# An MoE kernel whose eighth expert matrix no longer waits for the first gather of tokens

## The chip, the cores and the metric

The kernel runs on one core of a Trainium2 chip. The metric is the device time of one execution in microseconds. The profile is of one such execution; its times count from the first instruction.

## What is computed

Two blocks on 512 tokens of width 1024, in float32. The first is attention and a SwiGLU, the second a convolution and state-space mixer and then a mixture of experts. The change lies in the last part:

```python
def _hier_moe(xt, w_grp, b_grp, w_er, b_er, w1, w3, w2):
    ...                       # a group for each token, then two of the eight experts in the group
    xb = xt[buf_tok].reshape(n_blocks, MOE_BLOCK, d)

    def expert_block(args):
        xblk, e = args
        hdn = jax.nn.silu(xblk @ w1[e]) * (xblk @ w3[e])
        return hdn @ w2[e]

    yb = lax.map(expert_block, (xb, blk_e)).reshape(n_rows, d)
    return jnp.zeros_like(xt).at[buf_tok].add(yb * buf_w[:, None])
```

There are 64 experts, each with w1 and w3 of 1024x512 and w2 of 512x1024, 2 MB each: 192 matrices, 384 MB.

## The kernel before

Five engines run programs of their own, written out by hand, that wait on semaphores. Each expert is given a block of 64 token places, and all 192 matrices are loaded, whatever the router chose.

**The stream of matrices.** SyncE issues their loads in the order in which TensorE uses them (`use_order`): w1 and w3 of expert 0, of expert 1 and of expert 2, then w2 of expert 0, w1 and w3 of expert 3, w2 of expert 1, and so on. Counted from one, the sixth matrix is w3 of expert 2, the seventh w2 of expert 0, the eighth and ninth w1 and w3 of expert 3. In the code their `i` is 5, 6, 7 and 8. They go round nine buffers of 2 MB (`ring9`), some in `ring`, some in `arena`, so the names `ring<-in_w` and `arena<-in_w` in the profile are the same kind of load. From the tenth on, each waits until TensorE has used the matrix nine places earlier: the tenth and eleventh for expert 0's `mh` (the product with its w1 and w3). The first nine wait for what stands in their buffers: the first two for the last weights of the mixer, the third to fifth for the tile `so 7`, the fifth also for `m_hi`, the sixth to ninth for `mo 7`, the last tile of the mixer's output. The eighth has one wait more, `xg0`, the landing of the first gather (L3098); the ninth stands behind it in the queue.

**The tokens.** Beside this, ScalarE scales the normed tokens in four pieces of 128 (L1972), and sends each piece to DRAM (`n2_d`, printed as `n_d`) in its own queue (L1975, semaphores `n2d0` and `n2d1`). GpSimd waits for all four, and for the routing lists, and then gathers the rows of two experts with each indirect DMA (L2978): `rows(0)` signals `xg0`, `rows(1)` signals `xg1`. TensorE transposes what a gather brought (L1399) and multiplies with w1 and w3 (L1412, L1414); `silu`, the product and w2 follow (L1422, L1433), and GpSimd scatters the result to `y_d` (L2985). While TensorE has nothing to do in the routing it runs filler matmuls on constants (L878). The third gather waits until TensorE has transposed the first. When the experts are through, the results are gathered back by token and normed, and written out.

Of the kernel before, what the change touches and what calls it, by code (L numbers as in the profile page):

```python
# [533 lines left out]
def build_program(nc, a):  # L534
    with ExitStack() as ctx:
# [44 lines left out]
        def cols(x, a_):  # L580
            return x.rearrange("p (a b) -> p a b", a=a_)
# [180 lines left out]
        def released(i):  # L762

            if i in last_gran:
                out = [(sem["gr_lo"], last_gran[i] + 1)]
                for c, ld in enumerate((0, 1)):
                    if i == ld:
                        out.append((ps("km", c).full, ps("km", c).n + 1))
                for c, g in enumerate((9, 13)):
                    if i == grans[g][0]:  # L770
                        out.append((ps("vm", c).full, ps("vm", c).n + 1))
                return out
            n = [n for n, (ld, _) in ada_load.items() if ld == i][0]
            return [(sem["adv"], n + 1)]
# [26 lines left out]
        def matrix(*key):  # L801
            i = turn_of[key]
            ap, s = ring9[i % 9]
            return ap, s, before9[i % 9] + 16 * (i // 9 + 1)
# [2215 lines left out]
        def sp(e):  # L3020
# [64 lines left out]
            for i, (what, ex) in enumerate(use_order):  # L3085
                ap, s, _ = matrix(what, ex)
                if i < 2:
                    for rs, value in released(len(loads) - 2 + i):
                        w.wait_ge(rs, value)
                elif i < 9:  # L3090

                    u = ps("so" if i < 5 else "mo", 7)
                    w.wait_ge(u.full, u.n + 1)
                    if i == 4:
                        w.wait_ge(sem["m_hi"], 8)
                    if i == 7:

                        w.wait_ge(sem["xg0"], 16)  # L3098
                else:
                    kind, old = use_order[i - 9]  # L3100
                    u = ps("my" if kind == "w2" else "mh", old)
                    w.wait_ge(u.full, u.n + 1)
                src = a[what][ex].rearrange("(p k) n -> p k n", p=128)
                e.dma_start(cols(ap, 4 if what == "w2" else 8), src).then_inc(s, 16)
# [26 lines left out]

        block = ctx.enter_context(nc.Block())
        block.sync(sp)
        block.tensor(pe)
        block.scalar(act)
# [100 lines left out]
```

## Time and profile before

| | |
|---|---|
| time, median of 3 runs | 2436.85 us (2434.67 to 2438.25) |
| the profiled execution | 2434.93 us, its span 2433.1 us |
| TensorE matmul busy | 2265.1 us, 93% of the span |
| granted TensorE clock, mean | 0.969 |
| DMA, mean over the span | 246 GB/s |
| queue of SyncE (q1) | 564.39 MB, 59.4% of 16 engines' span |
| queue of ScalarE (q10) | 24.22 MB, 2.6% |
| queue of GpSimd (q0) | 8.46 MB, 1.1% |

The busy time of TensorE contains the fillers and the time in which a matmul stands in the pipeline, so 93% doesn't say that TensorE sets the end. The mean of 246 GB/s is one over unlike parts: the page's slices and the windows show them apart. "Landing" is the time from an issue to the semaphore of the DMA, with all that stands before it in the queues.

### The profile page before, as it was taken

The page shows a single profiled execution, that of the slowest core. Times are in us where ns is not written, and L with a number is a line of the kernel's source. Part 1 is how long each engine was busy: PE and PEld are TensorE (multiplying, and loading weights), DVE is VectorE, ACT ScalarE, POOL GpSimd, SP SyncE. Part 2 cuts the span into 40 slices and gives each one's busy share as a digit, 9 for nine tenths or more (in the row PEclk, how much of TensorE's full clock was granted, in tenths as well). Part 3 has the DMA queues.
Part 4 walks back from the last instruction along what each step waited for, and adds up shares of the span by engine and source line. Part 5 has one row for each costly group of instructions (what it writes and reads, how often), then busy time and mean ns, then how long its engine had stood idle before and what let it go on. Part 6 is the DMA issues. An engine that isn't in the chain of part 4 may idle for free.

```text
span 2433.1 us, 26164 instructions
## 1 busy us (share of the span) xinstructions
PE 2265.1 (93%) x10564; PEld 1411.8 (58%) x10564; DVE 1050.2 (43%) x1733; ACT 730.1 (30%) x1168; POOL 775.7 (32%) x489
## 2 busy tenths in 40 slices
PE   8999999999999999999999999888888888898884
PEld 6676578888887787777777873332322332232321
DVE  5566644443456999646675233111111111111113
ACT  4435643222233332557674231000000000000001
POOL 3335655554554443433236511111111111011000
PEclk9999999999999999999999999999899999999897
DMA  4231233634535243243345269999999999999996
GB/s 156 94 111 66 97 136 108 208 124 163 198 121 139 72 102 108 75 169 116 132 156 204 104 261 416 424 425 424 425 424 425 426 426 426 426 425 426 427 426 253
DMA packets 174984, 598.74 MB, mean 246 GB/s; under 512 B 18050, under 2 KB 96898, under 8 KB 149136
## 3 DMA queue, kind: packets, MB, share of 16 engines
q1 hardware_dynamic: 155568, 564.39, 59.4%
q10 hardware_dynamic: 8704, 24.22, 2.6%
q0 software_dynamic: 10592, 8.46, 1.1%
q8 instruction: 84, 1.38, 0.2%
q14 instruction: 36, 0.29, 0.0%
HBM read 593.19 MB, written 28.97 MB: 256 GB/s over the span
## 4 chain that ended last, share of the span: by engine, by line
PE 54%; DMA 29%; DVE 11%; ACT 3%; POOL 1%; issue 1%; SPq 0%; ACTq 0%; DVEq 0%; POOLq 0%
DMA arena<-in_w 18%; PE ps L851 11%; PE ps L853 10%; PE ps L852 10%; DMA ring<-in_w 9%; PE ps L1414 7%; DVE ps L2440 5%; PE ps L1412 2%; PE ps L1433 1%; PE ps L1095 1%; PE ps L1005 1%; PE ps L950 1%; PE ps L1071 1%; PE ps L1007 1%; PE ps L1006 1%
## 5 line engine op out<-in xcount | busy, mean ns | idle before, releaser
L2880 POOL TENSOR_TENSOR ring_r<-ring,ring_r 128x1024 fp32r<-128x1024 f32 (+2 forms) x215 | 513.1, 2393 | 655.2 <-ACT ring_r L1513 655.2
L851 PE MATMUL ps<-r,ring_r 128*128 128x512 f32 x1512 | 606.8, 401 | 4.0 <-POOL ring_r L2880 1.8
L853 PE MATMUL ps<-r,ring_r 128*128 128x512 f32 x1512 | 591.5, 391 | 0.0
L852 PE MATMUL ps<-r,ring_r 128*128 128x512 f32 x1512 | 591.1, 391 | 0.0
L1524 ACT ACTIVATE arena<-ps 128x512 f32<-128x512 f32 (+4 forms) x200 | 150.5, 761 | 1046.2 <-PE ps L1414 853.1
L1414 PE MATMUL ps<-arena 128*64 128x512 f32 x672 | 327.6, 645 | 67.2 <-DMA arena<-in_w 67.0
L1412 PE MATMUL ps<-arena 128*64 128x512 f32 x672 | 332.6, 645 | 0.0
L1513 ACT ACTIVATE ring_r<-ring 128x1024 fp32r<-128x1024 f32 x220 | 222.8, 1015 | 348.5 <-PE ps L853 191.8
L851 PEld LDWEIGHTS ps<-r,ring_r 128*128 128x128 f32 x1512 | 283.6, 188 | 75.3 <-issue 10.2
L2985 POOL DMA_INDIRECT y_d<-arena,cbm x64 | 63.7, 995 | 812.7 <-DVE arena L2834 558.9
L852 PEld LDWEIGHTS ps<-r,ring_r 128*128 128x128 f32 x1512 | 283.6, 188 | 64.6 <-issue 6.0
L853 PEld LDWEIGHTS ps<-r,ring_r 128*128 128x128 f32 x1512 | 283.3, 187 | 62.2
L2826 DVE TENSOR_TENSOR arena<-arena,ps 128x256 f32<-128x256 f32 x64 | 27.0, 421 | 613.1 <-ACT arena L1988 613.1
L1414 PEld LDWEIGHTS ps<-arena 128*64 128x64 f32 x672 | 95.7, 148 | 246.2 <-issue 151.4
L1414 PE MATMUL ps<-ring,arena 128*64 128x512 f32 x352 | 172.5, 648 | 35.8 <-DMA ring<-in_w 35.8
L1412 PE MATMUL ps<-ring,arena 128*64 128x512 f32 x352 | 175.6, 649 | 0.0
L1433 PE MATMUL ps<-ring,arena 128*64 128x512 f32 x672 | 153.5, 599 | 0.0
L2440 DVE SCALAR_TENSOR_TENSOR ps<-arena,params_sb,ps 128x512 f32<-128x512 f32 x232 | 153.1, 748 | 0.0
L1414 PEld LDWEIGHTS ps<-ring,arena 128*64 128x64 f32 x352 | 50.5, 149 | 131.0 <-issue 80.6
L1412 PEld LDWEIGHTS ps<-arena 128*64 128x64 f32 x672 | 94.6, 148 | 54.1 <-issue 52.5
L2834 DVE TENSOR_TENSOR arena<-ps,scr 128x512 f32<-128x512 f32 x64 | 44.3, 691 | 172.4 <-PE ps L1433 166.5
L1433 PEld LDWEIGHTS ps<-ring,arena 128*64 128x64 f32 x672 | 44.5, 136 | 79.0 <-issue 79.0
(372 smaller groups left out, 2539.6 us busy)
## 6 DMA issues: line engine op xcount, KB each, us to landing
arena<-in_w SPq DMA_DIRECT2D x106, 2048.0 KB, 34.9
ring<-in_w SPq DMA_DIRECT2D x86, 2048.0 KB, 36.7
ring<-in_w_ada SPq DMA_DIRECT2D x12, 2048.0 KB, 7.8
ring<-in_ffn_w_in SPq DMA_DIRECT2D x22, 1024.0 KB, 7.5
ring<-in_w_in SPq DMA_DIRECT2D x40, 512.0 KB, 6.2
ring<-in_w_in SPq DMA_DIRECT2D x8, 2048.0 KB, 9.1
ring<-in_fox_w_in SPq DMA_DIRECT2D x7, 2048.0 KB, 8.3
arena<-acs_d SPq DMA_DIRECT2D x16, 512.0 KB, 3.5
```

What stands on the lines that cost most here:

```text
L851: e.matmul(out, wh[:, k, :], X.hi[:, k0 + k, :], start=first and k == 0, stop=False)
L852: e.matmul(out, wh[:, k, :], X.lo[:, k0 + k, :], start=False, stop=False)
L853: m = e.matmul(out, wl[:, k, :], X.hi[:, k0 + k, :], start=False, stop=last and k == nk - 1)
L1412: e.matmul(u.ap[0:64], x, cols(w1, 8)[:, k, :], start=k == 0, stop=k == 7)
L1414: m = e.matmul(u.ap[64:128], x, cols(w3, 8)[:, k, :], start=k == 0, stop=k == 7)
L1433: m = e.matmul(u.ap[64 * hh:64 * hh + 64], HT[ex % 2][:, k, :], cols(w2, 4)[:, k, 512 * hh:512 * hh + 512], start=k == 0, stop=k == 3)
L1513: e.activation(GH[t], raw, ACT.Copy).then_inc(sem["gr_hi"], 1)
L1524: return e.activation(dst, u.ap if src is None else src, func, **how).then_inc(u.free, 1)
L2440: m = e.scalar_tensor_tensor(acc if i < 30 else cv[:, nt, :], u_rows[:, nt, i:i + T], PR[:, w0:w0 + 1], acc, ALU.mult, ALU.add)
L2834: e.tensor_tensor(YO[ex % 2], u.ap, G2, ALU.mult).then_inc(u.free, 1)
L2880: e.tensor_tensor(GL[t], grans[t][1], GH[t].bitcast(F32), ALU.subtract).then_inc(sem["gr_lo"], 1)
L2985: e.indirect_dma_start(a["y_d"], bass.IndirectOffsetOnAxis(ap=YROW[:, ex:ex + 1], axis=0), YO[ex % 2], None, bounds_check=4 * T - 1, oob_i ...
```

## The change

The condition for the additional wait is moved from `i == 7` to `i == 8`:

```diff
@@ -3093,7 +3093,7 @@
                     w.wait_ge(u.full, u.n + 1)
                     if i == 4:
                         w.wait_ge(sem["m_hi"], 8)
-                    if i == 7:
+                    if i == 8:
 
                         w.wait_ge(sem["xg0"], 16)
                 else:
```

In SyncE's queue, at the place between the fifth matrix and the twelfth, the rows are those of the program with what each waits for (`full3` is the tile `mo 7`, `full4` expert 0's `mh`):

```order
 L3104 DMA ring<-in_w 128x4096 [waits full3]
 L3104 DMA ring<-in_w 128x4096
+L3104 DMA arena<-in_w 128x4096
 L3104 DMA arena<-in_w 128x4096 [waits xg0]
-L3104 DMA arena<-in_w 128x4096
 L3104 DMA ring<-in_w 128x4096 [waits full4]
 L3104 DMA ring<-in_w 128x4096
```

The wait moved from the eighth matrix to the ninth. No load changed its place in the order, and the other four engines have the same instructions and waits.

On GpSimd the gathers stand at the place where the four writes to DRAM and the lists are waited for, in both kernels alike:

```order
208 L2978 DMA arena<-n_d,cbm 128x1024 [waits full3,full5,full4,full2,n2d1,n2d0,list]
209 L2978 DMA arena<-n_d,cbm 128x1024
210 L2978 DMA arena<-n_d,cbm 128x1024 [waits full1]
211 L2978 DMA arena<-n_d,cbm 128x1024 [waits full3]
```

Nothing moved here; the first of these rows is the one whose landing SyncE waits for.

## Rows read from the trace of the kernel before

**Rows 1.** The page: DMA in 40 slices, and issues (KB, us to landing).
```profile
DMA  4231233634535243243345269999999999999996
GB/s 156 94 111 66 97 136 108 208 124 163 198 121 139 72 102 108 75 169 116 132 156 204 104 261 416 424 425 424 425 424 425 426 426 426 426 425 426 427 426 253
...
arena<-in_w SPq DMA_DIRECT2D x106, 2048.0 KB, 34.9
```

**Rows 2.** Windows: stretch, length, each engine's busy us, clock, DMA share, GB/s.
```profile
1447.00:1459.00 12.00, 9.66 (x105) 7.18 (x105) 5.40 (x19) 3.95 (x5) 2.71 (x3) 0.93 0.51 179
1460.00:1480.00 20.00, 20.00 (x98) 7.19 (x98) 12.16 (x54) 3.83 (x4) 0.98 (x1) 0.98 1.01 419
```

**Rows 3.** Chain of waits (start, us, what): its first and last matrix load.
```profile
1506.65 28.62 DMA arena<-in_w
...
2363.45 37.00 DMA arena<-in_w
```

**Rows 4.** Timeline of SyncE's queue: start, us of issuing, line, number of loads.
```profile
1409.75 0.34 SPq L3104 DMA_DIRECT2D ring<-in_w  x1
...
1433.27 0.80 SPq L3104 DMA_DIRECT2D ring<-in_w  x2
1456.45 0.80 SPq L3104 DMA_DIRECT2D arena<-in_w  x2
1467.40 0.80 SPq L3104 DMA_DIRECT2D ring<-in_w  x2
```

**Rows 5.** Chain of waits from the last write of tokens to expert 0.
```profile
1449.65 2.72 DMA n_d<-arena
...
1453.38 1.12 POOL arena L2978
...
1454.80 3.06 DMA arena<-n_d,cbm
...
1461.35 0.43 PE ps L1412
```

**Rows 6.** Landings: second matrix, third and fourth (1411); sixth and seventh (1433).
```profile
arena<-in_w SPq DMA_DIRECT2D x1, 2048.0 KB, 13.2
...
L3104 SPq DMA_DIRECT2D arena<-in_w x2: 432/608/783, 1410.6 to 1411.1; - x2
...
DMA to landing us min/median/max: 17.6/19.8/22.0
...
DMA to landing us min/median/max: 7.9/10.9/13.9
```

**Rows 7.** Landings: write issued after 1442, write after 1449, final_g after 1476.
```profile
n_d<-arena ACTq DMA_DIRECT2D x1, 512.0 KB, 6.5
...
n_d<-arena ACTq DMA_DIRECT2D x1, 512.0 KB, 2.7
...
arena<-in_final_g ACTq DMA_DIRECT2D x1, 512.0 KB, 17.1
```

**Rows 8.** Landings: issues of 1456, issues of 1467, the gather of 1458.
```profile
DMA to landing us min/median/max: 8.5/11.1/13.6
...
DMA to landing us min/median/max: 9.7/12.5/15.3
...
arena<-n_d,cbm POOLq DMA_INDIRECT x1, 10.6
```

**Rows 9.** Timeline of TensorE at its stall, and windows (the clock after five engines).
```profile
1456.48 1.17 PE L1399 MATMUL ps<-consts_sb,arena 128*128 128x128 f32 x8 [2.08 <-DMA arena<-n_d,cbm]
...
1458.00:1459.00 1.00, 1.00 (x5) 1.00 (x6) 1.00 (x4) 0.00 (x0) 0.58 (x1) 0.50 0.74 246
1460.00:1461.00 1.00, 1.00 (x4) 0.28 (x4) 0.86 (x5) 0.00 (x0) 0.35 (x1) 0.61 1.03 410
1563.00:1566.00 3.00, 0.00 (x0) 0.00 (x0) 0.00 (x0) 0.00 (x0) 1.99 (x2) 1.00 0.97 415
1567.00:1570.00 3.00, 3.00 (x10) 0.94 (x8) 0.00 (x0) 0.00 (x0) 0.00 (x0) 0.50 1.00 418
```

## The prediction

> **What bounds the kernel now.** I read the page's slices first. From the 25th of the 40 on, that is from about 1460 us (a slice is 60.8 us), the core's DMA stands at 9 tenths in all but the last, near 425 GB/s, which is the part in which the 64 experts run [rows 1]. The windows give its start more closely: share 1.01 from 1460 to 1480 and only 0.51 from 1447 to 1459 [rows 2]. So in this part the time is that of a stream of 192 matrices. The last of them is issued at 2363.45 and lands 37.00 us later, at 2400.45, and what follows it (the last product and the output, to 2433.1) hangs on it [rows 3]. The chain waits for a matrix for the first time with one that is issued at 1506.65 and lands 28.62 us later [rows 3]. The end moves only if the continuous stretch of the stream starts earlier or later; what the stream does before is free, and TensorE's waits in it are a result of it.
>
> Where does the continuous stretch start? L3104's issues stand in SyncE's queue: one at 1409.75 with three right behind it, two at 1433.27, two at 1456.45 (these waited for the first gather), two at 1467.40, when expert 0's first two matrices have been used [rows 4]. The chain of waits shows what sets 1456.45: ACT writes the token rows in four pieces of 512 KB, the last issued at 1449.65 and landed 2.72 us later (1452.37); GpSimd issues the first gather at 1453.38 and the second at 1454.80, which lands 3.06 us later (1457.86); transposes follow, and then expert 0's matmuls [rows 5]. In this part the last wait is that for a write, not for a matrix.
>
> **The change part by part.** One issue, the eighth matrix (w1 of expert 3), no longer waits for the first gather. It follows the sixth and seventh, which are issued 0.4 us apart, so it goes out at about 1434.1 instead of 1456.45. The ninth alone now carries the wait. Nothing else is queued in between on SyncE, so the change adds no instruction. TensorE wants that matrix after three experts, some 50 us before the first wait for a matrix in the chain, so its earlier landing is worth nothing by itself. Two costs remain: what it does to the four writes, and what the stream makes of one matrix less behind the gather.
>
> _First, the writes._ A matrix in a backlog costs 4.9 us: of the four issued from 1409.75, the third lands 17.6 us after 1410.6 (1428.2) and the fourth 22.0 us after 1411.1 (1433.1) [rows 6]. Four writes of 512 KB are as many bytes as one matrix. So three matrices and four writes should end as the four-matrix burst did, 23.3 us after the first issue: 1433.27 + 23.3 = 1456.6. The same sum for before, two matrices and four writes, is 18.4 us (1428.2 - 1409.75), 1451.7; the trace has 1452.37, 0.7 later, since the last write comes too late to keep the engines full. So the last write can be later by 4.9 - 0.7 = **4.2 us**, if it is what ends last. It is late at all only if the writes get less than their share beside the matrices. The first write, issued at 1442.2 while the seventh matrix was still coming (landed 1433.6 + 13.9 = 1447.5), took 6.5 us; the last, alone, took 2.7 [rows 7, 6]. Its own transfer is 0.5 MB at 425 GB/s, 1.2 us, so sharing in equal bytes would have given 2.7 + 1.2 = 3.9. The 512 KB load of final_g beside a full stream took 17.1 us [rows 7], 14.4 over the 2.7. So a small transfer beside matrices gets far less than half, and writes two to four will stand behind the eighth matrix. The delay lies between 0 (writes served first) and 4.9; I take 4.2, the value of the byte sum, which the 6.5 and the 17.1 both stand nearest to.
>
> The Trainium skill bears on this and speaks against the change: DMA: Bandwidth & Descriptors, section Queues, rings and completion order, says that each DMA engine takes turns between its queues by packets, not by bytes. By that rule rows of 4 KB lose against rows of 16 KB, and the delay is the 4.2 us; by equal bytes it would be 1.2. The 6.5 us of the first write agree with the rule.
>
> _What the delay passes on._ The gather is next in the chain with 1.0 us between the write's landing and GpSimd's issue [rows 5], so GpSimd, the transposes and expert 0 all come 4.2 us later: gathers at 1457.6, ninth matrix at 1460.7, expert 0 behind that, and the tenth and eleventh matrices, whose buffers expert 0 frees, at 1467.40 + 4.2 = 1471.6. The ninth has landed by then: 1460.7 + 8.5 = 1469.2 [rows 8].
>
> _Second, the stream._ Before, the tenth matrix was issued into the rest of the ninth (issued 1456.85, landed 13.6 us later, 1470.4) and took 9.7 us, to 1477.1 [rows 8]. After, it finds an empty queue. The sixth did so and took 7.9 us [rows 6] (the ninth's neighbour, with the gathers beside it, took 8.5, which would make the sum 0.6 more). That gives 1471.6 + 7.9 = 1479.5, **2.4 us later**. The eleventh: 1467.8 + 15.3 = 1483.1 before; after, with the 13.2 of a second one of a burst [rows 6], 1472.0 + 13.2 = 1485.2, 2.1 later. The third gather was issued at 1458.4 and took 10.6 us [rows 8], so it and the fourth lay in the stream until the tenth was under way; now they are through earlier. I estimate that at 0.3 us. Sum: 4.2 - 1.9 - 0.3 = **+2.0 us**. From there on the stream is full as before (a median of 34.9 us to landing [rows 1] against 4.9 for one matrix), so the 2.0 reach the end unchanged. In words: the change takes one matrix (4.9 us) out of the stream behind the gather, but the place that it leaves isn't filled, because the tenth matrix needs a buffer that TensorE frees only at 1467.40; what was saved before the gather becomes idle DMA behind it, and the delay of the writes comes on top.
>
> The profiled execution took 2434.93 us for a span of 2433.1, 1.92 below the median of the three runs; against its own time the sum gives 2436.9, and against the median 2436.85 + 2.0 = **2438.9 us**.
>
> **The rivals.**
> - _The writes hold their own._ With sharing in equal bytes the last write lands 1.2 us later, with first place for the writes 0. The sum is then 1.2 - 2.2 = -1.0 us down to 0 - 2.2 = -2.2 us (1.9 + 0.3 being the 2.2): 2434.7 to 2435.9. For it: the last write is issued 2.5 us after the third and so meets the end of the eighth matrix only. Against it: 6.5 us for the first.
> - _The stream moves up by a whole matrix_, -4.9 us, 2431.9. It would need the tenth matrix to be issued without regard to expert 0. Its wait is in the code, and the issue at 1467.40 sits at the end of expert 0's matmuls. This is a cap on any gain.
> - _The clock makes it slower._ TensorE idles for 2.08 us until 1456.48, and its granted clock is 0.50 (the lower level, 1.2 GHz) from 1458 to 1459 and 0.61 on average from 1460 to 1461, so it is back about 4.1 us after the engine resumed [rows 9]. After a stall that covers all of 1563 to 1566 it is 0.50 from 1567 to 1570 [rows 9]. I expect the same here: 6.3 us of idle (1454.4 to 1460.7), low until about 1464.8, no more than the shift itself. The rival is that the longer idle leaves the clock at the lower level through all of expert 0. The expert's 16 pairs at 0.43 us each [rows 5] then take 0.86, and 15 of them cost 6.4 us more. Since the tenth matrix waits for them and the queue is empty, all of it reaches the end: +8.4 us, 2445.3. It decides in favour of slower from 2.9 us of such loss on, that is from 6.8 pairs at the low level beyond those of before.
> - That the eighth matrix isn't issued earlier after all can be left out: its buffer's wait (the mixer's last tile) is the one that the sixth and seventh pass.
>
> **How the numbers follow.** A measurement of this kernel can tell about 0.2% from no change, 4.9 us. Chances: my forecast (+0.3 to +3.5 us) 0.66; the writes hold their own (-2.2 to +0.3) 0.23; clock 0.07; a whole matrix gained 0.04, of which a part reads as no change. This gives faster 0.03, same 0.90, slower 0.07. The range: below, 2434.7 from the write rival, less 0.7 for the spread of the median (the three runs lie over 3.6 us); above, 2436.85 + 4.9 (the largest delay) - 1.9 + 1.0 (two or so pairs at the low clock) + 1.1 (spread) = 2442.0.
>
> **What would show it.** In SyncE's queue: three issues together from 1433.27, one at about 1460.7, two at about 1471.6 instead of 1467.40. The eighth lands some 20 us after its issue. The first write takes over 8 us and the last about 6.9 instead of 2.7. GpSimd issues the first gather at about 1457.6, TensorE's idle before its transposes grows from 2.1 to 6.3 us. The DMA share falls to near 0 twice, before 1460 and before 1472. The last matrix lands at about 2402.5. The forecast is wrong if the last write still takes under 4 us (then the first rival), or if the tenth matrix is issued later than 1473 (then the clock, or a wait behind the gather that I haven't seen); if both are as I say and the end has moved by over 5 us either way, the stream's rate has changed, which nothing in the trace announces.

## The result and the profile after

The changed kernel takes 2439.59 us (median of 22 runs, 2434.28 to 2443.78) against 2434.64 for the kernel before in 22 runs of its own: ratio 1.0020, 95% interval 1.0014 to 1.0026, that is 3.4 to 6.3 us slower. The forecast was +2.0 us, below the 0.2% that the prediction thought could be told from no change; the measured value sits on that border, and its interval begins about where the span that the forecast gave itself, +0.3 to +3.5 us, ends. The time lies in the range, but the forecast delay was less than half of what came. That 2438.9 us was forecast and 2439.59 measured is partly luck: the forecast was added to a median of three runs, 2436.85, and 22 runs put the kernel before at 2434.64, 2.2 us lower.

Two profiled executions can't be compared by the clock of the trace here. The sixth matrix is issued at 1433.27 us in the kernel before and at 1429.84 in the changed one, though nothing ahead of it differs; over the twelve profiles of this study that moment lies between 1429.84 and 1436.26. Most of the spread of the times seems to come from there: what follows the last matrix differs by only 0.4 us over the same profiles. From here on every time is therefore counted from the issue of the sixth matrix and written with a plus: before, the first gather is issued at +20.1 and the last matrix lands at +967.2.

SyncE's queue after, which answers to [rows 4]; the columns are start, time of issuing, line and number of loads:

```profile
1429.84 0.80 SPq L3104 DMA_DIRECT2D ring<-in_w  x2
1430.69 28.57 SPq L3104 DMA_DIRECT2D arena<-in_w  x2
1470.47 0.80 SPq L3104 DMA_DIRECT2D ring<-in_w  x2
```

The eighth follows the seventh at once; the merged row of 28.57 us is the eighth and the ninth, the latter issued at 1458.9 (+29.1). The tenth goes out at 1470.47, +40.6 instead of +34.1.

The landings after, first and last write of the token rows, then the seventh and eighth matrix, then the tenth and eleventh; they answer to [rows 7], [rows 6] and [rows 8]:

```profile
n_d<-arena ACTq DMA_DIRECT2D x1, 512.0 KB, 11.1
...
n_d<-arena ACTq DMA_DIRECT2D x1, 512.0 KB, 8.6
...
DMA to landing us min/median/max: 13.8/17.2/20.7
...
DMA to landing us min/median/max: 7.6/10.1/12.5
```

The writes took 6.5 and 2.7 us before. The tenth matrix, which took 9.7, takes 7.6 on the emptied queue.

The chain of waits after, from the last write on (start, us, what), beside [rows 5]:

```profile
1446.22 8.57 DMA n_d<-arena
...
1455.80 3.11 DMA arena<-n_d,cbm
...
1458.95 3.68 PE ps L1399 x16
1462.63 1.04 PE ps L1412
1463.67 0.01 PE ps L1414
1463.68 0.73 PE ps L1412
```

The write is the long piece: it lands at 1454.79, +24.9 instead of +19.1. The sixteen transposes take 3.68 us, at the lower level of the clock. And the windows (stretch, length, busy us of PE, PEld, DVE, ACT, POOL, then clock, DMA share, GB/s), which answer to [rows 2] and [rows 9]:

```profile
1443.00:1452.00 9.00, 7.97 (x97) 5.73 (x95) 3.97 (x14) 4.53 (x5) 0.00 (x0) 1.00 0.99 379
1452.00:1459.00 7.00, 0.04 (x1) 0.05 (x1) 0.00 (x0) 0.00 (x0) 2.13 (x2) 0.64 0.15 43
1459.00:1467.00 8.00, 8.00 (x34) 4.74 (x36) 6.41 (x26) 0.00 (x0) 1.97 (x2) 0.68 0.89 324
1467.00:1471.00 4.00, 4.00 (x22) 1.16 (x20) 2.31 (x15) 0.52 (x1) 0.00 (x0) 1.00 0.07 25
1473.00:1480.00 7.00, 7.00 (x40) 3.05 (x38) 1.78 (x6) 2.36 (x2) 0.00 (x0) 1.00 1.01 433
```

The DMA is idle twice: 85% of 7 us while the last write ends and the gather is made ready, and 93% of 4 us before the tenth matrix, 6.0 + 3.7 us. Before it was idle once, 49% of 12 us, 5.9 us [rows 2]. With the part shares in between (11% of 8 us) that is about 4.7 us more idle in a program whose end is that of a DMA stream. From 1473 on the stream is continuous as before. One window of 50 us from the issue of the sixth matrix takes in all of it, first before, then after:

```profile
1433.27:1483.27 50.00, 47.66 (x313) 27.11 (x312) 28.45 (x123) 17.21 (x18) 4.10 (x4) 0.97 0.86 341
1429.84:1479.84 50.00, 42.01 (x282) 25.80 (x282) 25.47 (x114) 16.42 (x16) 4.10 (x4) 0.90 0.76 292
```

The share falls from 0.86 to 0.76, which is 5.0 us more idle DMA, beside the 4.9 us of the runs.

### The profile page after: what moved, and what is told of

It reads as the page before. It is cut to its first block, busy times and chain, and to the rows that moved or that the text cites. A ratio compares the mean times of both kernels' runs of the same rounds, so it can differ in the third digit from the quotient of the medians.

```text
span 2436.4 us, 26164 instructions
## 1 busy us (share of the span) xinstructions
PE 2266.0 (93%) x10564; PEld 1410.4 (58%) x10564; DVE 1052.5 (43%) x1733; ACT 730.1 (30%) x1168; POOL 780.2 (32%) x489
## 4 chain that ended last, share of the span: by engine, by line
PE 53%; DMA 31%; DVE 10%; ACT 3%; POOL 1%; issue 1%; SPq 0%; ACTq 0%; DVEq 0%; POOLq 0%
DMA ring<-in_w 21%; PE ps L851 11%; PE ps L852 11%; PE ps L853 11%; DMA arena<-in_w 8%; PE ps L1414 7%; DVE ps L2440 5%; PE ps L1412 2%; PE ps L1433 1%; PE ps L1095 1%; PE ps L1005 1%; PE ps L950 1%; PE ps L1071 1%; PE ps L1007 1%; PE ps L1006 1%
## 5 line engine op out<-in xcount | busy, mean ns | idle before, releaser
L2826 DVE TENSOR_TENSOR arena<-arena,ps 128x256 f32<-128x256 f32 x64 | 26.9, 421 | 612.8 <-ACT arena L1988 612.8
L1414 PE MATMUL ps<-ring,arena 128*64 128x512 f32 x352 | 173.7, 652 | 40.3 <-DMA ring<-in_w 40.2
L1433 PEld LDWEIGHTS ps<-ring,arena 128*64 128x64 f32 x672 | 44.6, 137 | 78.9 <-issue 78.9
```

The lines of the kernel that those rows point to most:

```text
L1414: m = e.matmul(u.ap[64:128], x, cols(w3, 8)[:, k, :], start=k == 0, stop=k == 7)
L1433: m = e.matmul(u.ap[64 * hh:64 * hh + 64], HT[ex % 2][:, k, :], cols(w2, 4)[:, k, 512 * hh:512 * hh + 512], start=k == 0, stop=k == 3)
```

## The experiments

All ten kernels were timed beside the kernel before. This table has what their traces say, counted from the sixth matrix, and the ratio of the times. "Rest" is the landing of the last matrix less the issue of the tenth.

| kernel | last write lands | tenth issued | last matrix lands | rest | ratio to before (95%) |
|---|---|---|---|---|---|
| before | +19.1 | +34.1 | +967.2 | 933.1 | 1 |
| changed | +24.9 | +40.6 | +973.6 | 933.0 | 1.0020 (1.0014 to 1.0026) |
| e_small_rows | +24.9 | +40.2 | +972.7 | 932.5 | 1.0018 (1.0009 to 1.0027) |
| e_none_waits | +29.3 | +44.6 | +976.7 | 932.1 | 1.0045 (1.0031 to 1.0058) |
| e_seventh_waits | +19.0 | +36.0 | +971.5 | 935.5 | 1.0018 (1.0008 to 1.0027) |
| f_half_early | +21.5 | +36.3 | +968.8 | 932.4 | 1.0005 (0.9996 to 1.0014) |
| f_before_fill24 | +19.1 | +38.2 | +970.4 | 932.3 | 1.0010 (1.0001 to 1.0019) |
| f_before_fill10 | +19.1 | +32.9 | +968.8 | 935.8 | 0.9998 (0.9989 to 1.0007) |
| e_fillers | +25.2 | +42.5 | +974.9 | 932.5 | 1.0028 (1.0018 to 1.0039) |
| f_after_fill23 | +25.3 | +39.2 | +971.6 | 932.4 | 1.0009 (1.0000 to 1.0017) |
| g_eighth_after_writes | +19.1 | +39.0 | +972.0 | 933.0 | 1.0013 (1.0004 to 1.0022) |
| g_half_after_writes | +19.1 | +34.2 | +966.5 | 932.3 | 0.9995 (0.9986 to 1.0004) |

**Rows of 4 KB for the eighth matrix.** In the changed kernel:

```diff
+                if i == 7:
+                    for k in range(0, 8, 2):
+                        e.dma_start(cols(ap, 8)[:, k:k + 2, :], src[:, k:k + 2, :]).then_inc(s, 16)
+                    continue
                 e.dma_start(cols(ap, 4 if what == "w2" else 8), src).then_inc(s, 16)
```

with the values waited for at this buffer raised by 48.

> The changed kernel, but its eighth matrix is loaded by four DMAs of 512 KB with rows of 4 KB instead of one of 2 MB with rows of 16 KB; bytes and place in the queue are the same. Theory W (the eighth matrix takes turns with the four writes of the token rows, and a turn is a row, so long rows starve the writes): the last write lands 3.5 to 5 us after its issue instead of 8.6 in the changed kernel, the first gather is issued 21 to 23 us after the sixth matrix instead of 26.0, and the time comes back to within 2 us of the kernel before. Rival B (only the bytes in the queues count, whatever their rows): the last write still takes 8 to 9 us and the time is that of the changed kernel, about 5 us above the kernel before.

The last write, issued at 1447.17:

```profile
n_d<-arena ACTq DMA_DIRECT2D x1, 512.0 KB, 8.5
```

Rival B holds for what matters. The row length does matter for the earlier writes: the first three take 8.2 us each instead of 11.1, 10.9 and 9.8. But the last one lands at +24.9 in both, and the ratio is 1.0018. Whoever gets which turn, the last write is issued when three writes and a matrix are still in flight, and it ends when all of those bytes are through.

**More and less in front of the gather.** No matrix waits (the condition removed), the seventh waits too (`i == 6`), and half of the eighth goes early (in this one the condition at `i == 8` is removed too, and the values waited for at this buffer are raised by 16):

```diff
# e_none_waits
-                    if i == 8:
-
-                        w.wait_ge(sem["xg0"], 16)
# e_seventh_waits
-                    if i == 8:
+                    if i == 6:
# f_half_early
+                if i == 7:
+                    e.dma_start(cols(ap, 8)[:, 0:4, :], src[:, 0:4, :]).then_inc(s, 16)
+                    w.wait_ge(sem["xg0"], 16)
+                    e.dma_start(cols(ap, 8)[:, 4:8, :], src[:, 4:8, :]).then_inc(s, 16)
+                    continue
```

> No matrix waits for the gather: the eighth and the ninth both follow the seventh. Theory W: the last write lands another 4.5 to 5 us later than in the changed kernel (about 13 us after its issue), gather, expert 0 and the tenth matrix with it, and since the queue is empty then all of it reaches the end: about 10 us above the kernel before. Rival (the delay of the writes is used up with the eighth matrix, because the ninth moves after the last write): the time is within 1.5 us of the changed kernel.

> The wait for the first gather stands before the seventh matrix, so that one matrix less than before is loaded beside the writes and one more behind the gather. Theory W with the count of idle DMA: the last write and the gather come at the time of the kernel before (the write took 2.7 us there, alone already), 2 MB that moved before the gather now move behind it, in a stretch without idle DMA, so the tenth lands 4.9 us later: 4 to 5 us slower than the kernel before. Rival: if the writes gain as much from the missing seventh matrix as they lost by the eighth, the gather comes up to 4 us earlier and the time stays within 1 us of the kernel before.

> Half of the change: the first half of the eighth matrix (1 MB) follows the seventh, the second half waits for the gather with the ninth. By bytes the last write lands 2.5 us earlier than in the changed kernel: 22.0 to 22.8 us after the sixth matrix's issue (19.1 in the kernel before, 24.9 in the changed one). The tenth is issued at 36.5 to 38, and the time is 2.5 to 3.5 us above the kernel before. Rival (any bytes in front of the writes cost the whole delay, or half a matrix fits into the idle DMA for nothing): the time of the changed kernel, or that of the kernel before.

The last write, first with no matrix waiting, then with the seventh waiting:

```profile
n_d<-arena ACTq DMA_DIRECT2D x1, 512.0 KB, 12.9
```

```profile
n_d<-arena ACTq DMA_DIRECT2D x1, 512.0 KB, 2.6
```

The delay grows with the bytes in front: 0 with one matrix less than before (+19.0), 2.4 us for half a matrix, 5.8 for one, 10.2 for two. The tenth matrix follows it by 15 us each time (34.1 - 19.1 = 15.0; 14.8; 15.7; 15.3). With none waiting the ratio is 1.0045, 11 us with an interval of 7.5 to 14.1, where about 10 were expected; the last matrix lands 9.5 us later. For half a matrix I had expected the last write at 22.0 to 22.8 and a time 2.5 to 3.5 us above: the write lands at +21.5, earlier than that, the last matrix 1.6 us later than before, and the time is 1.2 us above with an interval from -1.0 to +3.4. The write and the tenth matrix, 2.4 and 2.2 us later, are clear; that this reaches the end isn't, since the end of a single profile can be off by as much (see f_before_fill10 below).

The seventh behind the gather is the other side. The writes take 2.6 us, yet the last matrix lands 4.3 us later, since one matrix more stands in the continuous stretch. SyncE's queue in that kernel:

```profile
1436.26 23.46 SPq L3104 DMA_DIRECT2D ring<-in_w  x2
1459.77 0.91 SPq L3104 DMA_DIRECT2D arena<-in_w  x2
1472.25 0.80 SPq L3104 DMA_DIRECT2D ring<-in_w  x2
```

Its tenth matrix goes at +36.0, 1.9 later than before, although the write landed on time. That is mostly the clock. TensorE resumed at 1459.43 after 2.03 us of idle, as in the kernel before, and idled once more for 0.61 us before the second gather's transposes (0.26 us before); it was still at the lower level here, 7 us after it resumed (window, length, busy us of five engines, clock, DMA share, GB/s):

```profile
1466.00:1467.00 1.00, 1.00 (x4) 0.24 (x2) 0.88 (x5) 0.00 (x0) 0.00 (x0) 0.50 1.05 442
```

It costs nothing in this kernel: the DMA share is 1.05, and the rest is 935.5, 2.4 more than in the kernel before, so the queue was really full at that point. So moving the boundary by one matrix costs 4 to 6 us in either direction (last landings 6.4 and 4.3 us later). Both are idle DMA ahead of the continuous stretch: over the 50 us from the sixth matrix the share is 0.76 in the changed kernel and 0.77 in this one, against 0.86, that is 5.0 and 4.5 us. Here the idle time stands beside the writes, in the place of the seventh matrix.

**A late TensorE alone.** The kernel before, with more filler matmuls between the routing and the transposes. No DMA instruction is touched; the third and fourth gather, which wait for the transposes of the first two, come later with them (+30.7 and +32.0 instead of +25.2 and +27.4):

```diff
-            fill(6, "mx", 0, 0)
+            fill(24, "mx", 0, 0)
```

> The kernel before with 24 instead of 6 filler matmuls (0.44 us each) ahead of the transposes: TensorE comes to them about 5.8 us later, while every DMA of the kernel before, the eighth and ninth matrix among them, keeps its time. It measures by itself what a late expert 0 costs. Theory T (the end follows the issue of the tenth matrix, one for one, since the queue is as good as empty by then): the tenth is issued 4 to 4.5 us later than in the kernel before (34.1 us after the sixth there), the last matrix lands 3 to 4.5 us later, and the time is 3 to 4.5 us above. Rival from the prediction (the kernel before has 2.2 us of the stream still queued at the tenth's issue): 1.9 to 2.3 us above.

```profile
1430.87 0.80 SPq L3104 DMA_DIRECT2D ring<-in_w  x2
1454.05 0.80 SPq L3104 DMA_DIRECT2D arena<-in_w  x2
1469.02 0.80 SPq L3104 DMA_DIRECT2D ring<-in_w  x2
```

The eighth and ninth go at +23.2 as before, the tenth at +38.2, 4.0 later. The last matrix lands 3.2 us later. So in this profile a late tenth costs all but 0.8 us, and what the kernel before has queued at that moment is worth 0.8 us, not the 2.2 of the prediction. The time, +2.4 us with an interval of 0.2 to 4.6, doesn't separate 3.2 from 1.8. The trace speaks for 3.2: from the eighteenth matrix on the landings are 3.0 to 3.5 us later than before, and the DMA share over the 50 us is 0.80, 3.0 us more idle. So does the table: in all kernels that issue the tenth at +34.1 or later with the seventh ahead of the gather the rest is 932.1 to 933.1, so 0 to 1 us of the tenth's delay is given back.

**The clock.** The kernel before with 10 fillers and the changed kernel with 34, then 23:

> The kernel before with 10 instead of 6 fillers, just enough to fill TensorE's idle of 2.1 us before the first gather lands, so that its clock stays at the upper level. The tenth matrix is issued 1.5 to 2 us earlier (32 to 32.6 us after the sixth instead of 34.1). Theory T with a stream that is continuous behind the gather: the ninth matrix is still moving, the gain is at most 0.6 us and the time that of the kernel before. Rival (the end follows the tenth also in this direction): 1.5 to 2 us faster.

> The changed kernel with 34 instead of 6 filler matmuls on TensorE before the transposes, enough to last until the first gather lands. Theory C (part of the loss is the granted clock, which is at 0.50 from 1454 to 1464 in the changed kernel after 8 us without a matmul): the sixteen transposes take 1.8 us instead of 3.7, expert 0's first two matmuls 0.9 instead of 1.8, the tenth matrix is issued about 2.5 us earlier than in the changed kernel, and the time falls by 2 to 2.5 us, to 2.5 to 3 above the kernel before. If the clock has no part in it (the tenth waits for something else, or the stream absorbs it), the time stays at that of the changed kernel.

> The changed kernel with 23 fillers, which should end 0.5 us before the first gather lands; 34 overshot it by 4 us. Theory C, the clock's part alone: the sixteen transposes take under 2.0 us instead of 3.7, the tenth matrix is issued 1.5 to 2.2 us earlier than in the changed kernel (38.5 to 39.1 after the sixth instead of 40.6), all of it reaches the end: 3 to 3.5 us above the kernel before. If the clock has no part: 5 us above.

The 34 overshot, and the 2 to 2.5 us that I had expected to win became a loss: each filler takes about 0.43 us, and they kept TensorE from the transposes until 1465.34, 4 us after the first gather had landed (1458.39 + 3.0). Its time, 1.0028, is a second case of a late TensorE. But its clock stayed at 1.00, and the sixteen transposes took half as long:

```profile
1465.34 1.97 PE L1399 MATMUL ps<-consts_sb,arena 128*128 128x128 f32 x16
```

With 23, from the first gather's issue to the tenth matrix it is 1469.26 - 1456.38 = 12.9 us; in the changed kernel it is 1470.47 - 1455.80 = 14.7, in the kernel before 1467.40 - 1453.38 = 14.0. So the lower level costs the changed kernel 1.8 us and the kernel before 1.1, a difference of 0.7. The last matrix lands 2.0 us earlier than in the changed kernel, and the ratio falls to 1.0009, 2.2 us (0 to 4.1), where 3 to 3.5 were expected. The transposes, expected under 2.0 us, take 2.7 from first to last, 0.56 of it a wait for the second gather. In the kernel before, 10 fillers bring the tenth forward by 1.2 us (+32.9) and no gain: the time is 0.9998, and the rest grows to 935.8. In that direction the stream is the bound. The last landing of this one profile, +968.8, even is 1.6 us late, and that has nothing to do with the edit: up to the twentieth matrix the landings are 0 to 0.6 us earlier than before, the twenty-first is 1.5 us later, and from there the difference stays. Fifteen of its sixteen semaphore steps came by +101.8 and only the last at +103.5: one engine had fallen behind. What made it do so isn't known. So the last landing of a single profile is good to about 1.5 us. I had expected the tenth at 32.0 to 32.6; the second gather's landing held it.

**Behind the writes, before the gather.** The eighth matrix waits for the four writes; then only half of it, with 10 fillers, as the one candidate for a faster version:

```diff
+                    if i == 7:
+                        w.wait_ge(sem["n2d0"], 32)
+                        w.wait_ge(sem["n2d1"], 32)
```

> The eighth matrix waits for the landing of the four writes instead of for the gather; it is issued about 19.2 us after the sixth (23.2 in the kernel before), into the DMA's idle stretch, but beside the two gathers. The ninth waits for the first gather. Theory T (who stands beside matrices waits): the writes are as in the kernel before (2.7 us for the last), the first gather takes 6 to 9 us instead of 3.1, the tenth matrix is issued 37.5 to 41 us after the sixth (34.1 before), and the time is 3 to 6 us above the kernel before. Rival (the gather is small and its rows slip in between): the gather takes under 4 us, the tenth stays within 0.7 us of 34.1, and the time is that of the kernel before, since the stream behind the gather has 0.8 us to give.

> An attempt at a version faster than both: only the first half of the eighth matrix (1 MB) is issued when the four writes have landed, the second half and the ninth wait for the first gather, and TensorE has 10 fillers instead of 6 so that its clock stays up. Theory T: the first gather takes 1 to 2.5 us more than 3.1, the tenth is issued at 33.5 to 35.5 after the sixth (34.1 before), and the last matrix lands at 965.8 to 967.8 after the sixth (967.2 before): no difference to the kernel before that can be measured, at best 1.4 us. If the gather isn't hindered: tenth at 32.9, the last matrix at 965.2, 2 us faster. If it is hindered as by a whole matrix: 3 us slower.

Landings with the whole eighth matrix behind the writes: that matrix, and the first gather, issued 0.9 us after it:

```profile
arena<-in_w SPq DMA_DIRECT2D x1, 2048.0 KB, 8.5
arena<-n_d,cbm POOLq DMA_INDIRECT x1, 7.7
```

The gather takes 7.7 us instead of 3.1, with the writes at their 2.7: here the gather is starved and not a write, and the tenth goes at +39.0, the ratio is 1.0013. With half a matrix the gather takes 4.7, the tenth keeps its place (+34.2), and the last matrix lands 0.7 us earlier than in the kernel before. It keeps its place because the clock stayed at 1.00 in this profile: the sixteen transposes take 1.97 us, in the kernel before 3.40. The 10 fillers don't account for it, since TensorE still idled for 1.97 us ahead of the transposes, nearly as long as the 2.08 us after which the clock fell in the kernel before. The ratio is 0.9995 with an interval from 0.9986 to 1.0004: no version here is shown to be faster than the kernel before.

## Why the prediction was right in kind and short in size

- **What bounds the kernel, and where the change acts: right.** The chain after has the write, the gather and expert 0 before the tenth matrix, and the continuous stream behind it. The gap in the DMA before the tenth matrix came as forecast.
- **One of the prediction's own signs of being wrong was met.** It named a tenth matrix issued later than 1473, which is +39.7 here; it went at +40.6. Of the two causes that it gave for that, the clock is one and makes 0.7 us; the other part is the write's larger delay, not a wait behind the gather.
- **The delay of the writes: right in kind, 4.2 forecast, 5.8 measured, so 1.6 short.** The sum took a burst of four matrices (23.3 us) for three matrices and four writes. The writes make it longer: +24.9 after, and with the ninth matrix too +29.3 instead of 28.2. In the changed kernel the DMA share is down to 0.15 from 1452 on, while the last write lands only at 1454.79. The writes' queue (q10) moves 96% of what sixteen engines could from 1451 to 1452, then 17%, 12% and 2% in the next three microseconds, which is three engines' worth or less. The write's semaphore counts to sixteen: in the changed kernel thirteen of the steps come between +22.4 and +22.8 and the last three at +23.5, +24.5 and +24.9; in the kernel before all sixteen come between +18.8 and +19.1. So most of the write is 3.8 us late, close to the 4.2 of the byte sum, and the rest of the delay is that of the last two or three steps. The sum of the kernel before was 0.7 us short for the same kind of burst, the changed kernel's 1.6; the prediction took that second one for nothing.
- **Whose turn it is: without influence on the last write.** The rule of the Trainium skill (DMA: Bandwidth & Descriptors, Queues, rings and completion order) agrees with the first write, which fell from 11.1 to 8.2 us when the rows were made equal. The 6.5 us that the prediction took as its sign were weaker than they looked: fourteen of that write's sixteen semaphore steps came within 4.9 us of its issue, and the last two at 6.1 and 6.5. The price that I hung on it, 4.2 against 1.2 us, was wrong: with equal rows the last write lands at the same time. The 1.2 looked at one write beside a matrix and left out the three writes that it stands behind.
- **The clock: forecast at nothing, 0.7 us.** I expected the lower level to last as long after the longer idle as after the short one, and 6.3 us of idle. It was 8.0 us. The level was low from 1454 on, already in the idle, and until about 1464.2, 5.2 us after TensorE resumed, against 4.3 before (the prediction read 4.1; a mean of 0.61 from 1460 to 1461 is the lower level until 1460.8). Two windows of the changed kernel show it:

```profile
1454.00:1459.00 5.00, 0.04 (x1) 0.05 (x1) 0.00 (x0) 0.00 (x0) 2.13 (x2) 0.50 0.14 38
1459.00:1464.00 5.00, 5.00 (x20) 3.76 (x22) 3.72 (x14) 0.00 (x0) 1.59 (x2) 0.50 0.89 317
```

  The two filler kernels confirm the 0.7: with the clock at 1.00 the way from the first gather's issue to the tenth matrix is 12.9 us in both. The rival that the clock makes it slower had the right mechanism and nine times the size (6.4 us).
- **What the stream gives back: forecast 2.2, measured about 0.1 to 0.9.** This step failed. I read a queue of 1.9 us from the landing times (9.7 against 7.9 for the tenth), plus 0.3 for the gathers. The tenth did land 2.1 us sooner after its issue, but later landings lost it again: the twelfth, issued at +47.8 in the changed kernel, lands at +60.9, 5.0 after the one of before, the tenth only 4.4. From the thirteenth to the twenty-first the landings are 5.4 to 6.0 us later than before, so there about 1 us is given back. The delay of TensorE alone (f_before_fill24) puts it at 0.8 us. The likely reason, not shown by itself, is that the time to landing of one matrix also holds its start and its last semaphore step, which overlap with the matrix ahead; a shorter one is then no sign of a shorter queue.
- Together: 5.8 + 0.7 = 6.5 us for the tenth matrix, less 0.1 in this profile, gives the 6.4 of the last landing (less 0.8 by the law of f_before_fill24 it would be 5.7); the 22 runs say 4.9, with 3.4 to 6.3. The forecast was 4.2 + 0 - 2.2 = 2.0. The 6.4 of the two profiles lies just above what the runs allow. Landings depend on the slowest engine: up to the twenty-first matrix they are about 5.5 us later than before, from the twenty-second on about 6.5. The idle DMA is 5.0 us. The runs allow the 5.0, the 5.5 and the 5.7; which of them it is stays open.
- **The byte-fair rival** (2434.7 to 2435.9) fell with the last write's 8.6 us. **The whole matrix gained** was rightly kept as a cap.

## What to carry to other kernels

Before a load is moved forward into a stretch where its queue is idle, ask which small transfer shares that stretch and what hangs on it. Here 2 MB in front of a 512 KB write delayed that write by 5.8 us, more than the 4.9 us of the 2 MB, and the write's reader was what refilled the stream. In a ring of buffers, an earlier load helps only if the next one can be issued earlier too; otherwise the idle time moves behind it. And to see what a change costs a stream, add up the idle DMA of one fixed stretch before and after (here 5.0 us); the landing times of single matrices misled by 1 to 2 us.

## What the runs showed of the hardware

- The last of four writes of 512 KB, issued beside a matrix still in flight, took 8.6 us with rows of 16 KB in that matrix, 8.5 with rows of 4 KB, and 2.7 with no matrix beside it. Row lengths changed only the earlier writes (the first from 11.1 to 8.2 us). Those can overtake: with the eighth and ninth matrix ahead (e_none_waits) the first write landed at +19.5 and the ninth, issued before it, at +26.9.
- The first gather (up to 128 rows) takes 3.1 us with no matrix beside it, 4.7 beside 1 MB and 7.7 beside 2 MB.
- The last few engines lag. In the changed kernel thirteen of the sixteen semaphore steps of the last write came by +22.8 and the last at +24.9, with a DMA share of 0.15 from 1452 on. The seventh matrix of the kernel before had fourteen steps by +12.5 and the last at +14.3. In the full stream the engines drift apart: the sixteen steps of its last matrix lie between +953.1 and +967.2.
- How long TensorE's granted clock stays at the lower level after a stall is not fixed: 4.3 us from the first transpose on after 2.1 us of idle in the kernel before, 7.8 us after 2.0 us (and 0.6 us more of idle) in e_seventh_waits, 5.2 us after 8.0 us in the changed kernel. Nor is it fixed whether it falls: after 1.97 us of idle in g_half_after_writes it stayed at 1.00. With the idle filled with matmuls but for 0.9 and 0.6 us (f_after_fill23) it stayed at 1.00 too, worth 1.8 us between the gather and the tenth matrix.
